# Neighbourhood attention in tiles of 8 rows by 16 columns, with logits and their maximum in one VectorE instruction

## The edit

Queries and keys of mixer C's latent tokens are stored in four groups of 16 columns by 8 rows, and the values are brought into the same order through DRAM; a block of queries then reads its own group and the groups beside it, two or three in place of four. The bias table follows. The output is written back in grid order. For both mixers, scaling is folded into the query gain, and four `tensor_tensor_reduce` (two heads, local and context) write the logits and their running maximum. The reciprocal is taken of the sums alone and then copied out wide. The banks are given back after the context logits and a drain.

```diff
-        rpb = pj[:, 0:8, :].rearrange("p a b -> p (a b)")[:, 0:4 * 16 * L].rearrange(
-            "p (h m c) -> p h m c", h=4, m=16)
+        rpb = pj[:, 0:8, :].rearrange("p a b -> p (a b)")[:, 0:4 * 7 * P].rearrange(
+            "p (h b r c) -> p h b r c", h=4, b=7, r=8)
...
+        vrows = nc.dram_tensor("vrows", (4, 8, 16, WCOL), F32, kind="Internal").ap()
...
+        def grid(x):
+            return x[:, NP_TOK:T].rearrange("p (r g c) -> p r g c", r=8, g=4)
+
+        def grouped(x):
+            return x[:, NP_TOK:T].rearrange("p (g r c) -> p r g c", r=8, g=4)
...
         def product_out(j):
 
             if j < NBLK:
-                return pj[:, ORDER[j], :], pair(j % 2)
+                dst, src = pj[:, ORDER[j], :], pair(j % 2)
+                if NQ <= ORDER[j] < NK + 2:
+                    return ((dst[:, 0:NP_TOK], src[:, 0:NP_TOK]), (grouped(dst), grid(src)))
+                return ((dst, src),)
             h, t = divmod(j - NBLK, 5)
-            return (vtok[:, t, 0:WCOL] if h == 0 else vtok[:, t, WCOL:V_COLS]), pair(j % 2)[:, 0:(WCOL, V_COLS - WCOL)[h]]
+            return (((vtok[:, t, 0:WCOL] if h == 0 else vtok[:, t, WCOL:V_COLS]),
+                     pair(j % 2)[:, 0:(WCOL, V_COLS - WCOL)[h]]),)
...
-                    dst, src = product_out(p - 1)
-                    nc.scalar.mul(dst, src, 1.0 / W_SCALE).then_inc(S["prod_free_a"], 1)
+                    for dst, src in product_out(p - 1):
+                        ins = nc.scalar.mul(dst, src, 1.0 / W_SCALE)
+                    ins.then_inc(S["prod_free_a"], 1)
...
-                    dst, src = product_out(p - 1)
-                    nc.vector.tensor_scalar(dst, src, 1.0 / W_SCALE, None, ALU.mult).then_inc(S["prod_free_v"], 1)
+                    for dst, src in product_out(p - 1):
+                        ins = nc.vector.tensor_scalar(dst, src, 1.0 / W_SCALE, None, ALU.mult)
+                    ins.then_inc(S["prod_free_v"], 1)
...
-            part = rpb.rearrange("p h m c -> p (h m) c")[:, 8 * i:8 * i + 8, :]
-            nc.vector.tensor_tensor(part, part, nmask[:, 1, :].unsqueeze(1).to_broadcast([P, 8, L]), ALU.add)
+            b0, b1 = ((0, 4), (4, 7))[i % 2]
+            part = rpb[:, i // 2, b0:b1]
+            nc.vector.tensor_tensor(part, part, nmask[:, b0:b1, :].unsqueeze(2).to_broadcast([P, b1 - b0, 8, 16]), ALU.add)
...
                         else:
                             q, k, o, c, vc = NQ + i, NK + i, OC + i, 1 + i, (P + 2 * L * i, P + 2 * L * i + L)
                             heads = (2 * i, 2 * i + 1)
-                            loc = [0] if t == 0 else [1, 2, 3, 4]
+                            loc = [0] if t == 0 else list(range(max(1, t - 1), min(4, t + 1) + 1))
                         yield dict(t=t, kind=kind, heads=heads, q=q, k=k, o=o, c=c, vc=vc, loc=loc, ctx=0 if t == 0 else 2,
                                    nl=P * len(loc), n=P * len(loc) + (PAST if t else 0))
...
             n = x["n"] // P
+            if i == 0:
+                pe.wait_ge(S["v_grouped"], 16 * (l + 1))
             for j in range(n):
                 for p, h in enumerate(HALVES):
...
+        def nothing(l, n):
+            return par[:, l, C_ZERO:C_ZERO + 1].to_broadcast([P, n])
...
         def logits_dve(dve, l, i):
             x = PAIRS[i]
             dve.wait_ge(S["sc_ready"], l * NPR + i + 1)
@@ -1552,29 +1571,31 @@
                 dve.wait_ge(S["pt_ready"], l * NU + 2 * i - 2)
             sc = ps[:, 0:1024].rearrange("p (u c) -> p u c", u=2)[:, :, 0:nl]
             if x["t"] == 0:
-                ins = nc.vector.tensor_scalar(lg[:, :, 0:nl], sc, L ** -0.5, None, ALU.mult)
+                bias = [nothing(l, nl)] * 2
             elif x["kind"] == "B":
                 m0 = (x["loc"][0] - x["t"] + 1) * P
-                nc.vector.scalar_tensor_tensor(lg[:, :, 0:nl], sc, L ** -0.5,
-                                               swamask[:, m0:m0 + nl].unsqueeze(1).to_broadcast([P, 2, nl]), ALU.mult, ALU.add)
+                bias = [swamask[:, m0:m0 + nl]] * 2
             else:
-                m0, h = 7 - 2 * (x["t"] - 1), x["heads"][0]
-                bias = rpb[:, h:h + 2, m0:m0 + 8, :].rearrange("p h m c -> p h (m c)")
-                nc.vector.scalar_tensor_tensor(lg[:, :, 0:nl], sc, L ** -0.5, bias, ALU.mult, ALU.add)
+                b0, b1 = ((0, 2), (2, 5), (2, 5), (5, 7))[x["t"] - 1]
+                bias = [rpb[:, h, b0:b1].rearrange("p b r c -> p (b r c)") for h in x["heads"]]
+            local = att[:, 16 + 2 * (i % 2):18 + 2 * (i % 2)]
+            top = local if x["ctx"] else att[:, a:a + 2]
+            for p in range(2):
+                floor = par[:, l, C_SINK + x["heads"][p]:C_SINK + x["heads"][p] + 1] if x["kind"] == "B" else -3e38
+                ins = nc.vector.tensor_tensor_reduce(lg[:, p, 0:nl], sc[:, p], bias[p], 1.0, floor, ALU.add, ALU.max,
+                                                     top[:, p:p + 1])
             if l == 0 and i in LATE_AT:
                 nc.vector.tensor_copy(mrow(0, LATE_AT[i]), bank(2)[:, 256:512]).then_inc(S["mod_row"], 1)
-            if x["ctx"]:
-                ins = nc.vector.tensor_scalar(lg[:, :, nl:n], ps[:, 1024:2048].rearrange("p (u c) -> p u c", u=2)[:, :, 0:PAST],
-                                              L ** -0.5, None, ALU.mult)
-            ins.then_inc(S["lg_read"], 1)
-            w = n
             if x["kind"] == "B":
                 c = C_SINK + x["heads"][0]
                 nc.vector.tensor_copy(lg[:, :, n:n + 1], par[:, l, c:c + 3:2].unsqueeze(2))
-                w = n + 1
-            dve.drain()
-            nc.vector.tensor_reduce(att[:, a:a + 2], lg[:, :, 0:w], AX.X, ALU.max)
-            dve.drain()
+            dve.drain()
+            if x["ctx"]:
+                for p in range(2):
+                    ins = nc.vector.tensor_tensor_reduce(lg[:, p, nl:n], bank(2 + p)[:, 0:PAST], nothing(l, PAST), 1.0,
+                                                         local[:, p:p + 1], ALU.add, ALU.max, att[:, a + p:a + p + 1])
+                dve.drain()
+            ins.then_inc(S["lg_read"], 1)
             nc.vector.tensor_scalar(att[:, a + 2:a + 4], att[:, a:a + 2], -1.0, None, ALU.mult).then_inc(S["lg_ready"], 1)
 
         def attn_dve(dve, l):
@@ -1588,13 +1609,18 @@
                         dve.wait_ge(S["pv_ready"], l * NPR + i - 2)
                     dve.wait_ge(S["p_ready"], l * NU + 2 * i)
                     a = 8 + 2 * ((i - 1) % 2)
-                    nc.vector.reciprocal(att_rec(i - 1),
-                                         att[:, a:a + 2].unsqueeze(2).to_broadcast([P, 2, L])).then_inc(S["r_ready"], 1)
+                    nc.vector.reciprocal(att[:, a + 12:a + 14], att[:, a:a + 2])
+                    dve.drain()
+                    nc.vector.tensor_copy(att_rec(i - 1),
+                                          att[:, a + 12:a + 14].unsqueeze(2).to_broadcast([P, 2, L])).then_inc(S["r_ready"], 1)
                 if i >= 3:
                     x = PAIRS[i - 3]
                     dve.wait_ge(S["rb_ready"], l * NPR + i - 2)
-                    nc.vector.tensor_tensor(hT[:, x["o"], x["t"] * P:(x["t"] + 1) * P], pv_bank(i - 3)[:, 0:P],
-                                            att_row(i - 3), ALU.mult).then_inc(S["o_free"], 1)
+                    o, pv, row = hT[:, x["o"], x["t"] * P:(x["t"] + 1) * P], pv_bank(i - 3)[:, 0:P], att_row(i - 3)
+                    if x["kind"] == "C" and x["t"]:
+                        o = grid(hT[:, x["o"], :])[:, :, x["t"] - 1]
+                        pv, row = (y.rearrange("p (r c) -> p r c", r=8) for y in (pv, row))
+                    nc.vector.tensor_tensor(o, pv, row, ALU.mult).then_inc(S["o_free"], 1)
             meet("dve", dve)
...
+                pool.dma_start(rpb.rearrange("p h b r c -> p (h b r c)"), A["rpb"][l]).then_inc(S["rpb_loaded"], 16)
                 pool.dma_start(A["new_sta"][l], st_a[0][:]).then_inc(S["states_out"], 16)
                 pool.wait_ge(S["new_kv"], l + 1)
                 pool.dma_start(A["new_k"][l], pj[:, SK, 0:NP_TOK]).then_inc(S["states_out"], 16)
                 pool.dma_start(A["new_nk"][l], pj[:, NK:NK + 2, 0:NP_TOK]).then_inc(S["states_out"], 16)
                 pool.dma_start(A["new_v"][l], vtok[:, 0, :]).then_inc(S["states_out"], 16)
+                for p in range(0, P, 16):
+                    pool.dma_start(vrows[p % L // 16, p // L::2].rearrange("r c d -> c r d"),
+                                   vtok[p:p + 16, 1:5, P:V_COLS]).then_inc(S["v_stored"], 16)
+                pool.wait_ge(S["v_stored"], 128 * (l + 1))
+                pool.dma_start(vtok[:, 1:5, P:V_COLS],
+                               vrows.rearrange("g r c d -> (r c) g d")).then_inc(S["v_grouped"], 16)
                 pool.wait_ge(S["mixer_d_done"], l + 1)
...
+            for c in (C_SQN, C_NQN):
+                nc.vector.tensor_scalar(par[:, :, c:c + 1], par[:, :, c:c + 1], L ** -0.5, None, ALU.mult)
...
```

(24 more changed lines are left out.)

## What the kernel has to compute

```python
kh = min(NA_KH, rows)                      # 8 rows of 8
cs = jnp.clip(col - NA_KW // 2, 0, GRID_W - NA_KW)
col_mask = (col[None, :] >= cs[:, None]) & (col[None, :] < cs[:, None] + NA_KW)
...
l_loc = jnp.einsum('bhqd,bhrkd->bhqrk', qr, kr) * scale + bias[None]
l_loc = jnp.where(col_mask[:, None, :], l_loc, NEG_INF).reshape(b, h, GRID_W, nloc)
l_ctx = jnp.einsum('bhqd,bhpd->bhqp', qr, ck) * scale
p = jax.nn.softmax(jnp.concatenate([l_loc, l_ctx], axis=-1), axis=-1)
...
return einsum(p_loc, vr) + einsum(p_ctx, cv)
```

## Baseline

| What | us |
|---|---|
| Time, median of 3 (2447.66 to 2449.43) | 2448.89 |
| Span of the profiled execution | 2445.5 |
| TensorE (PE) busy | 2182.3 (89%) |
| VectorE (DVE) busy | 1592.7 (65%) |
| ScalarE (ACT) busy | 1094.5 (45%) |
| Window of second attention stage, 1590 to 1690: PE, DVE, ACT busy | 83.8, 84.3, 62.8 |

### One profiled run, no edit

How to read it: one execution, slowest core, us unless ns; L and a number is a source line. 1 busy time by engine, 2 the same in 40 slices (tenths; PEclk the granted TensorE clock), 3 DMA queues, 4 the chain that set the end, 5 groups by cost and what they waited for, 6 DMA issues and landing times.

```text
span 2445.5 us, 52023 instructions
## 1 busy us (share of the span) xinstructions
PE 2182.3 (89%) x22734; PEld 1372.9 (56%) x22734; DVE 1592.7 (65%) x2501; ACT 1094.5 (45%) x1400; POOL 84.2 (3%) x94
## 2 busy tenths in 40 slices
PE   2999988777989999998999988887879999999894
PEld 1566678755545555554566678755554454444442
DVE  3656545577355454456746545586469999988796
ACT  3333412346142222213333422365347878877683
POOL 0000000000000000000000000000000111100001
PEclk7999979889989999999999979888869999999897
DMA  8210010052143435121211010010069999998895
GB/s 311 78 56 34 8 39 4 32 226 92 70 172 121 173 146 233 53 87 35 78 53 36 1 46 4 19 55 1 1 278 403 406 406 406 405 403 347 331 372 213
DMA packets 58290, 381.23 MB, mean 156 GB/s; under 512 B 7280, under 2 KB 8432, under 8 KB 16592
## 3 DMA queue, kind: packets, MB, share of 16 engines
q1 hardware_dynamic: 46704, 321.01, 33.4%
q0 software_dynamic: 11360, 56.89, 6.0%
HBM read 362.41 MB, written 15.47 MB: 155 GB/s over the span
## 4 chain that ended last, share of the span: by engine, by line
PE 76%; DVE 13%; ACT 5%; DVEq 2%; DMA 2%; issue 1%; SPq 1%; ACTq 0%; POOL 0%; PEldq 0%
PE ps L147 11%; PE ps L148 11%; PE ps L149 11%; PE ps L1983 7%; PE ps L1957 5%; PE ps L1959 5%; PE ps L1958 5%; PE ps L320 2%; PE ps L1259 2%; PE ps L1255 2%; PE ps L1243 1%; DVE att L1576 1%; PE ps L1512 1%; PE ps L1265 1%; DVE work L260 1%
## 5 line engine op out<-in xcount | busy, mean ns | idle before, releaser
L147 PE MATMUL ps<-scan,work 128*128 128x512 f16 (+1 forms) x1024 | 286.6, 304 | 40.1 <-DVE work L260 32.8
L148 PE MATMUL ps<-scan,work 128*128 128x512 f16 (+1 forms) x1024 | 287.7, 304 | 0.0
L149 PE MATMUL ps<-scan,work 128*128 128x512 f16 (+1 forms) x1024 | 284.3, 303 | 0.0
L1941 DVE SCALAR_TENSOR_TENSOR work<-ring,work 128x2048 f16<-128x2048 f32 x68 | 154.1, 2287 | 21.3 <-ACT work L1937 21.3
L1664 DVE SCALAR_TENSOR_TENSOR xT<-ps,mod,xT 128x128 f32<-128x128 f32 x208 | 102.3, 544 | 96.0 <-PE ps L149 96.0
L147 PEld LDWEIGHTS ps<-scan,work 128*128 128x128 f16 x1024 | 100.8, 98 | 112.3 <-issue 32.2
L147 PE MATMUL ps<-pj,scan 128*128 128x128 f16 (+1 forms) x544 | 152.2, 304 | 10.4 <-DVE pj L495 7.4
L1941 DVE SCALAR_TENSOR_TENSOR scan<-ring,scan 128x2048 f16<-128x2048 f32 x68 | 155.5, 2288 | 8.4 <-ACT scan L1937 8.4
L1941 DVE SCALAR_TENSOR_TENSOR pj<-hT,pj 128x2048 f16<-128x2048 f32 x68 | 152.5, 2284 | 6.3 <-ACT pj L1937 6.3
L148 PE MATMUL ps<-pj,scan 128*128 128x128 f16 (+1 forms) x544 | 154.9, 304 | 0.0
L260 DVE SCALAR_TENSOR_TENSOR work<-ring,work 128x2048 f16<-128x2048 f32 x52 | 118.5, 2288 | 55.8 <-ACT work L253 55.3
(11 more groups left out here) (416 smaller groups left out, 5081.4 us busy)
## 6 DMA issues: line engine op xcount, KB each, us to landing
ring<-in_e SPq DMA_DIRECT2D x136, 1024.0 KB, 8.4
hT<-in_e SPq DMA_DIRECT2D x68, 1024.0 KB, 8.0
ring<-in_d SPq DMA_DIRECT2D x33, 1024.0 KB, 6.5
ring<-in_wmod SPq DMA_DIRECT2D x24, 1024.0 KB, 9.3
ring<-in_win SPq DMA_DIRECT2D x24, 1024.0 KB, 4.9
pj<-in_wmod POOLq DMA_DIRECT2D x12, 1024.0 KB, 7.0
hT<-in_wmod POOLq DMA_DIRECT2D x12, 1024.0 KB, 15.9
yslots<-pj POOLq DMA_DIRECT2D x17, 512.0 KB, 8.6
```

Of the source, the lines that this page charges most:

```text
L147: nc.tensor.matmul(out, w[0], x[0], start=start, stop=False)
L148: nc.tensor.matmul(out, w[0], x[1], start=False, stop=False)
L149: return nc.tensor.matmul(out, w[1], x[0], start=False, stop=stop)
L1941: nc.vector.scalar_tensor_tensor(msplit(n)[1], mring(n), W_SCALE, msplit(n)[0], ALU.mult, ALU.subtract).then_inc(S["m_used"], 1)
```

## Expected

VectorE was taken to set attention's pace before, TensorE after. Gains of 12 to 13 us in the second layer and 10 in the first, less 1 to 2 for split evictions: net 21, so 2428 us, range 2417 to 2438.

## Measured

Run time went down by 0.58%.

The changed kernel took 2434.41 us, median of 4 runs (2431.79 to 2437.93), against 2448.27 us for the kernel before in the same session: a ratio of 0.9942, 95% interval 0.993 to 0.9954, some 14 us. The prediction was 2428, in a range of 2417 to 2438.

What follows compares the result with a forecast made beforehand.

Steps and rivals of the forecast that it cites:

- the relief of VectorE: Attention, both layers: separate maximum pass gone, reciprocal reads 2 elements per partition instead of 128; VectorE no longer binds.
- The cost of the instructions: Attention: four combined instructions estimated at 2.0 us for three key groups and 1.7 us for two.
- Doubled cost per element: Attention: combined instruction takes twice as long per element; VectorE pair 5.1 or 4.5 us, about 2456 us; slower: 0.04.
- TensorE would bind once VectorE was relieved: Attention pairs: VectorE falls to 3.1 or 2.8 us; TensorE binds at 4.1 us for three groups, 3.4 for two.
- the 4.25 forecast: Attention: expected period of 4.25 us for a pair with three key groups, 3.6 us with two.
- The window pairs: Attention, per layer: pairs from 4.4 and 4.15 us gain 4 x 0.15 + 4 x 0.55 = 2.8 us.
- The neighbourhood pairs before the last block: Second layer's attention: 2 x 1.25 + 4 x 0.6 = 4.9 us, within 7.4 for all neighbourhood pairs.
- The last two pairs: End of second layer's attention, neighbourhood pairs: put at 2.5 us, within 7.4 for all neighbourhood pairs.
- the prompt pairs with the drain: Attention, per layer: prompt pairs and the shorter drain at the end give 2 to 3 us.
- The first layer: First layer's attention: gain counted as 10 us, since modulation products take 15.6 us of TensorE in the same stretch.
- The split evictions: Evictions of queries and keys, now split: to cost 1 to 2 us.
- The values: Regrouping of the values: can start at 305 us, long before attention, and should be hidden.

Runs made afterwards that it cites:

- VectorE's part alone: Kernel before, four key groups and old layout, given only the combined logits and maximum, folded scale and narrow reciprocal: 2453.97 us, ratio 1.0025.

## Looking back

### Why the prediction was right in the total and wrong in its mechanism

The kernel became about 14 us faster (2434.41 against 2448.27, ratio 0.9942); 21 us were forecast, and the measured time lies inside the range, though the relief of VectorE that the forecast was built on brought 0.4 us in the two attention stages together, on the old tiles as on the new.

**The main cause is the smaller tiles, not the combined instruction.** With the tiles alone, and the logits, maximum and reciprocal of before, the two attention stages took 97.70 and 81.08 us, against 104.81 and 90.85 before and 97.91 and 80.50 with the whole change; the kernel took 2431.49 us. With the combined instruction and the narrow reciprocal alone, on four key groups, the stages took 105.26 and 90.02 us, and the kernel 2453.97 against 2448.12: no gain. Two or three key groups in place of four shorten every part of a neighbourhood pair: scores, transposes, exponentials, copies and value products. In the second stage the tiles alone took TensorE's busy time from 81.76 to 71.63 us and VectorE's from 78.15 to 71.42.

**The cost of the instructions was right.** The four combined instructions were put at 2.0 us for three groups and measured 2.07 by their means (2.20 in a window pair, whose starting value is read from memory). Doubled cost per element, the strongest rival named, did not come.

**The step that failed is that TensorE would bind once VectorE was relieved.** It went: VectorE sets the pace, its pair falls to 3.1 us, TensorE then binds at about 4.1, so a window pair with three groups falls from 4.4 to 4.25 us. In fact it rose from 4.38 to 4.50. Neither engine was full: of the 80.50 us of the second stage TensorE was busy 71.37 and VectorE 48.33. The pair ran in a loop across both: scores 1.28 us, transposes that stand next in TensorE's order 0.91 with the handover, and then logits 2.31 until the score banks are free again. Before, the banks came back after the additions, 1.72 us after the first logits began, and the maximum was taken while the next scores ran; in the combined instruction the maximum sits inside the hold, and the context logits also wait for a drain between. What each of these adds to the hold no run separates. On the same tiles the new code took 23 us of work from VectorE in the second stage (71.42 to 48.33), and VectorE now waited 19.2 us for transposes. A third pair of logits buffers, which lets the logits start before those transposes, brought the pair to 4.13 us and the second stage from 80.50 to 76.40 us with the same TensorE work. That shows the loop, and that the 4.1 us of TensorE were sized rightly.

**A forecast met by luck.** Neighbourhood pairs with three groups came mostly every 4.30 us, close to the 4.25 forecast. But with the tiles alone, where VectorE still set the pace with its old code, they took 4.31: the relief from which 4.25 was reckoned had no part in it.

**Term by term in the second layer.** The window pairs were to give 2.8 us and gave 0.04 (33.39 to 33.35). Those with two groups had also been taken at 4.15 us, where the trace before has 3.84 to 4.26 from one pair's first logits to the next, 3.98 in the mean. The neighbourhood pairs before the last block were to give 4.9 (2 x 1.25 + 4 x 0.6) and gave 4.45; with the tiles alone they gave 4.26. The last two pairs were put at 2.5, and the prompt pairs with the drain at 2 to 3; the prompt pairs gave 0.05, but the last block with the drain gave 5.8 us (18.87 to 13.06). There nothing is left to overlap with, and exponentials, transposes, copies and value products run one after the other, each on four chunks of 128 in place of six. About 1.6 us of it is put down to the clock, as the difference to the first layer: before, TensorE ran the last 6.3 us at 0.73 of full speed, after at 1.00, and the first layer's last block, at 1.00 in both, gave 4.17. In the five other kernels traced here the last block took the same in both layers within 0.01 us.

```profile
1683.00:1689.30 6.30, 5.60 (x62) 5.03 (x62) 0.86 (x3) 1.33 (x3) 0.00 (x0) 0.73 0.01 3
```

```profile
1669.00:1674.60 5.60, 4.14 (x60) 3.35 (x56) 1.27 (x5) 2.55 (x7) 0.00 (x0) 1.00 0.01 3
```

These rows are the end of the second stage before and after the change (us, busy of TensorE, weight loads, VectorE, ScalarE, GpSimd, then the granted clock).

**The first layer gave 6.9 us and not 10.** The weights of the modulation products were a suspect, since their loads lie on the chain of waits. With the products moved to later pairs the wait of 2.1 us went, and the stage fell by only 0.7 us, so they explain little. The first stage was longer than the second by 13.96 us before and 17.41 after. Some 1.6 of these 3.45 us are again the clock at the end of the second stage before. Whether VectorE's pace had hidden part of the 15.6 us of products is open: with the tiles alone, where VectorE still set the pace, the difference was already 16.62 us, though TensorE also waited longer for weights there (3.9 us against 2.1). No run took the products away.

**What was expected to cost did not.** The split evictions were put at 1 to 2 us; the long stretch with the second projection took 789.13 us against 789.05. The values were back in their tiles some 170 us before attention began and delayed nothing in either layer.

**Another 2.7 us was given back in the scans of the second layer** (207.84 to 210.54), with the same work at a clock of 0.85 in place of 0.87. With the tiles alone the same stretch took 207.63. No run tells why the clock fell there.

### What to carry to other kernels

Before costing a relief, follow who holds which buffer: an engine that is busy 86% of a stage can be freed of a third of its work for nothing (here 78.15 to 51.84 us on four key groups, with the stage 0.8 us shorter), if the work was done beside another engine and the new form is done inside the loop between them. Fusing a reduction into the instruction that empties a PSUM bank lengthened the hold on that bank here, from 1.72 to 2.31 us in a window pair, and the next scores stood behind it. Price less work (fewer tiles) and faster work separately, and look at the drain of a stage by itself, where every step counts in full.

### What the runs showed of the hardware

The combined instruction shows up as two entries, the pass and an accumulator read of 83 ns. The Trainium skill says as much in "VectorE: DVE Perf Modes", section "Two Vector instructions with no wait between them": an operation that also writes out its accumulator is two instructions. The trace agrees, and the next pass starts together with the read: at 1640.73 and 1641.27 us for passes of 0.62 us. A pass took 422 ns on 256 elements and 555 on 384 with a constant as its starting value, and 481 and 616 with one read from memory: some 60 ns more. The wide reciprocal cost 952 ns for 128 elements, against 164 for 2.

Where the code of a stretch was the same, kernels still differed there by several us, along with TensorE's granted clock. The scans before the first attention, from 300 us on, took between 194.91 and 202.85 us in these profiled executions, at a mean granted clock of 0.87 and 0.82 of full speed, that is at a mix of its two levels of 1.2 and 2.4 GHz; nearly the same number of instructions kept TensorE busy for 156.73 and 166.49 us. With VectorE's part alone the two stretches of scans were together 9.7 us longer than before and the two attention stages 0.4 us shorter, and the kernel's median was 5.9 us higher (2453.97 against 2448.12). Differences of a few tenths of a per cent are better read from the stage.
